# Routing matmuls of two blocks put together, and one small table moved in memory

## The chip, the cores and the metric

The kernel runs on one core of a Trainium2 chip. Its metric is the device time of one execution in microseconds (us), taken as the median of several runs. Five engines work side by side: TensorE (PE, matmuls; PEld are its weight loads), VectorE (DVE), ScalarE (ACT), GpSimd (POOL) and SyncE (SP, which only issues DMAs here).

## The reference, cut to what matters

The model is a stack of mixers, cross attentions and feed-forward layers over 256 tokens of width 1024. The change touches the two PEER layers. A PEER layer routes each token to 128 of 16,384 experts (8 heads with 16 picks each) and sums the gated expert outputs:

```python
cand = (s1[..., :, None] + s2[..., None, :])...          # two lists of 16 keys per head
top, pos = lax.top_k(cand, PEER_TOPK)
eid = i1 * N_KEYS + i2                                   # of the 16 picked pairs
g = jax.nn.softmax(top, axis=-1)...
act = jax.nn.gelu(jnp.einsum('td,ted->te', xb, u[eid]))
return jnp.einsum('te,ted->td', g * act, v[eid])
```

## The kernel before

Everything is computed transposed: features lie on the 128 partitions, the 256 tokens along the free axis. Expert weights aren't gathered. A layer multiplies all 16,384 rows of `u` (128 blocks of 128 experts), applies gelu, multiplies by a dense table of gates `gates[expert in block, block, token]` which is zero for experts not picked, and multiplies by all of `v` (128 blocks again).

**Weights.** Every weight block of 128 x 1024 floats is streamed by SP into a ring of two slots of two blocks (L656 to L660), then split in two parts whose products together give nearly full precision: ACT copies it, rounded, into `wH` (`split_high`, L540), DVE subtracts to get the rest `wL` (`split_low`, L551). There are `NBUF` = 4 buffers of each. The activations are split in the same way (`hnH`, `hnL`; `wgtH`, `wgtL`). One product is three matmuls (`product`, L796 to L798: high x high, high x low, low x high).

**One PEER layer on PE**, in the order of the code:

- `acts(i, c)`, the up product of block c: 8 chunks of 3 matmuls, so 24 matmuls of 256 columns, into PSUM bank c % 4. Weights `wH`, `wL` are the stationary operand; `hnH`, `hnL` stream through. 40 blocks (`AHEAD`) go first, while DVE still finds the top 16s.
- `tokens(i, j)`, the routing of four tokens: for each of the four one matmul of two one-hot tables of 128 columns (L1016) builds that token's column of `gates`. Each such float matmul stands in the trace as two passes, so a call is eight records of L1016. It writes PSUM bank 4 + j. There are 64 calls in a layer. Before the change each stands behind one up product: `acts`, `tokens`, `acts`, `tokens`, ... for blocks 40 to 103.
- up products of the last 24 blocks alone, then `outs(i, c)`, the down product of block c: 12 matmuls of 512 columns. Here the gated activations `wgtH`, `wgtL` are the stationary operand and the weights `wH`, `wL` stream. 128 blocks a layer, 3072 matmuls in the two layers.

**DVE** in the routing stretch: `rows(i, j)` makes the one-hot tables of four tokens (eight instructions, L1996 and L1997) in one half of `onehot`, whose two halves serve two calls; it waits until the `tokens` call two earlier has been done. Then comes `split_low` of one block, three blocks ahead of the one on PE. **ACT**: `acted(i, c)` applies gelu to the bank of block c (L1478), makes `wH` of block c + 4 (L540) and issues a DMA that parks the activations; `gated(i, j)` copies the routing bank into `gates` (L1488).

All of this order is written out by hand; there is no scheduler. The engines meet at semaphores (`u_done`, `w_low`, `onehots`, `g_done`, `g_read`).

**Places in memory.** Tiles are laid out in the order in which they are allocated. Of the matmul operands, counted in bytes within a partition modulo 256: `wH`, `wL`, `wgtH`, `wgtL` start at 128; `hnH`, `hnL` and the operands of most other products (`memH`, `ml_nH`, `ff_aH`, ...) at 64. Each step within these tiles that a matmul makes is a multiple of 512 bytes.

Of the kernel before, what the change touches and what calls it, by code (L numbers as in the profile page):

```python
# [18 lines left out]
P = 128  # L19
# [67 lines left out]
AHEAD = 40  # L87
POOLED = AHEAD + 3
# [227 lines left out]
def build_stacks(nc, x, mem, vecs, cst, w_stream, iw_w, sinks, rel_bias, c_cnt, c_neg, c_masks, c_bucket,  # L316
# [25 lines left out]
    with ExitStack() as ctx:  # L342
        def sb(name, shape, dt=F32):
            return ctx.enter_context(nc.sbuf_tensor(name, shape, dt))
# [4 lines left out]
        def stage(*wanted):  # L349

            with ExitStack() as scope:
                held = [scope.enter_context(nc.sbuf_tensor(name, [P] + list(shape), dt)) for name, shape, dt in wanted]
                return [t[tuple([slice(None)] * (len(w[1]) + 1))] for t, w in zip(held, wanted)]
# [70 lines left out]
        wH, wL = sb("wH", [P, NBUF, BLK], F32R), sb("wL", [P, NBUF, BLK], F32R)  # L424


        (sq,) = stage(("sq", [DC, T], F32))
        (onehot,) = stage(("onehot", [16, P], F32))
        act_in, wgtH, wgtL = stage(("act_in", [4, T], F32), ("wgtH", [2, T], F32R), ("wgtL", [2, T], F32R))
        sb("shared", [P, DC * T])  # L430
        small = sb("small", [P, 96])
        snk = sb("snk", [P, 16])

        hnH, hnL = sb("hnH", [P, DC, T], F32R), sb("hnL", [P, DC, T], F32R)
# [22 lines left out]
        def V(name, c):  # L457
            return vec[:, VOFF[name] + c:VOFF[name] + c + 1]
# [87 lines left out]
        def split_low(eng, b, i=0):  # L546

            if isinstance(i, int) and any(b in (r.start, r.stop) for r in pools):
                eng.wait_ge(w_low, b)
            eng.wait_ge(w_high, i * 4 + (b + 1))  # L550
            eng.tensor_tensor(wL[:, b % NBUF, :], raw(b), wH[:, b % NBUF, :].bitcast(F32),  # L551
                              ALU.subtract).then_inc(w_low, 1)

        def raw(b):
            return ring[:, b // 2 % SLOTS, b % 2 * BLK:(b % 2 + 1) * BLK]
# [212 lines left out]
        def _(pe):  # L768
# [24 lines left out]
            def product(dst, left, right, start, stop):  # L793

                (lh, ll), (rh, rl) = left, right
                pe.matmul(dst, lh, rh, start=start, stop=False, skip_group_check=True)  # L796
                pe.matmul(dst, lh, rl, start=False, stop=False, skip_group_check=True)  # L797
                return pe.matmul(dst, ll, rh, start=False, stop=stop, skip_group_check=True)  # L798
# [5 lines left out]
            def both(pair, *ix):  # L804

                return pair[0][ix], pair[1][ix]
# [160 lines left out]
            def peer(l):  # L967
# [21 lines left out]
                n0, b0 = NO[(p + "slotT", 0)], BNO[(p + "u", 0)]  # L989
# [3 lines left out]
                def evacuated(b):  # L993
                    pe.wait_ge(read_by[reader[held[b]]], rank[held[b]])

                def acts(i, c):
                    if isinstance(i, int) and 4 * i + c < BANKS:
                        evacuated(c)
                    else:
                        pe.wait_ge(u_read, i * 4 + (l * N_KEYS + c + 1 - BANKS))  # L1000
                    pe.wait_ge(w_low, i * 4 + (b0 + c + 1))
                    blk = both((wH, wL), FULL, (b0 + c) % NBUF)
                    for k in range(DC):
                        last = product(psum[c % BANKS][:, 0:T], both(blk, FULL, slice(k * P, (k + 1) * P)),
                                       both(hn, FULL, k), k == 0, k == DC - 1)
                    last.then_inc(u_done, 1)

                def tokens(i, j):
                    if not isinstance(i, int):
                        pe.wait_ge(g_read, i * 4 + (l * T // 4 + j + 1 - BANKS))  # L1010
                    elif j >= NT:
                        evacuated(BANKS + j)
                    pe.wait_ge(onehots, i * 4 + (l * T // 4 + j + 1))
                    for m in range(4):
                        k = (4 * j + m) % 8
                        last = pe.matmul(psacc[j][:, m * P:(m + 1) * P], onehot[:, k, :], onehot[:, 8 + k, :],  # L1016
                                         start=True, stop=True)
                    last.then_inc(g_done, 1)
# [26 lines left out]
                    last.then_inc(group_done, 1)  # L1045
                for j in range(2):
                    acts(0, AHEAD - 2 + j)
                for j in range(4):
                    acts(0, AHEAD + j)
                    tokens(0, j)  # L1050
                with pe.Fori(1, T // 16) as i:
                    for j in range(4):
                        acts(i, AHEAD + j)
                        tokens(i, j)
                with pe.Fori(0, (N_KEYS - AHEAD - T // 4) // 4) as i:
                    for j in range(4):
                        acts(i, AHEAD + T // 4 + j)
# [223 lines left out]
        def _(act):  # L1281
# [161 lines left out]
            def peer(l):  # L1443
# [26 lines left out]
                b0 = BNO[(p + "u", 0)]  # L1470
                assert fed[id(act)][0] == b0 + NBUF

                def acted(i, c):

                    act.wait_ge(u_done, i * 4 + (l * N_KEYS + c + 1))
                    if l or not isinstance(i, int) or 4 * i + c >= 2:
                        act.wait_ge(act_parked[c % 2], i * 32 + 16 * (l * N_KEYS // 2 + c // 2))
                    act.activation(act_out[:, c % 2, :], psum[c % BANKS][:, 0:T],  # L1478
                                   ACT.Gelu_apprx_tanh).then_inc(u_read, 1)
                    split_high(act, b0 + NBUF + c, i)  # L1480
                    act.wait_ge(u_read, i * 4 + (l * N_KEYS + c + 1))
                    act.dma_start(act_dram[bass.ds(i * 4 + c, 1)].rearrange("a p t -> p a t"),
                                  act_out[:, c % 2, :].unsqueeze(1)).then_inc(act_parked[c % 2], 16)

                def gated(i, j):

                    act.wait_ge(g_done, i * 4 + (l * T // 4 + j + 1))
                    act.activation(gates[:, :, bass.ds(i * 16 + 4 * j, 4)],  # L1488
                                   psacc[j][:, :].rearrange("p (t n) -> p n t", t=4), ACT.Copy).then_inc(g_read, 1)
# [35 lines left out]
                for buf in kv_parked:  # L1525
                    act.wait_ge(buf, 16 * 6)
                with act.Fori(0, T // 16) as i:
                    for j in range(4):
                        acted(i, AHEAD + j)
                        gated(i, j)  # L1530
                for j in range(4):
                    acts_back(0, j)
                with act.Fori(0, (N_KEYS - AHEAD - T // 4) // 4 - 1) as i:
# [201 lines left out]
        def _(dve):  # L1735
# [3 lines left out]
            def link(ins):  # L1739

                links[0] += 1
                ins.then_inc(chain_v, 1)
                dve.wait_ge(chain_v, links[0])
# [146 lines left out]
            def peer(l):  # L1890
# [3 lines left out]
                b0 = BNO[(p + "u", 0)]  # L1894
# [94 lines left out]
                def rows(i, j):  # L1989
                    if not isinstance(i, int) or j >= 2:  # L1990

                        dve.wait_ge(g_done, i * 4 + (l * T // 4 + j - 1))
                    for m in range(4):
                        k = (4 * j + m) % 8
                        tok = i * 16 + (4 * j + m)
                        dve.tensor_scalar(onehot[:, k, :], iota, slotT[:, 2, bass.ds(tok, 1)], None, ALU.is_equal)  # L1996
                        last = dve.tensor_scalar(onehot[:, 8 + k, :], iota, slotT[:, 1, bass.ds(tok, 1)],  # L1997
                                                 slotT[:, 0, bass.ds(tok, 1)], ALU.is_equal, ALU.mult)
                    last.then_inc(onehots, 1)
# [10 lines left out]
                    dve.tensor_tensor(wgtL[:, c % 2, :].unsqueeze(1), gates[:, bass.ds(i * 4 + c, 1), :],  # L2010
                                      wgtH[:, c % 2, :].bitcast(F32).unsqueeze(1), ALU.subtract).then_inc(wgt_low, 1)

                for j in range(4):
                    rows(0, j)
                    if j == 0:
                        split_low(dve, b0 + POOLED - 1)
                    split_low(dve, b0 + POOLED + j)
                with dve.Fori(1, T // 16) as i:
                    for j in range(4):
                        rows(i, j)  # L2020
                        split_low(dve, b0 + POOLED + j, i)
                with dve.Fori(0, (N_KEYS - AHEAD - T // 4) // 4 - 1) as i:
                    for j in range(4):
                        split_low(dve, b0 + POOLED + T // 4 + j, i)
# [114 lines left out]
            def gated(j):  # L2139

                link(dve.scalar_tensor_tensor(ev_z[:, j, :], ev_cu[:, j, 1:257], V("even_conv_w", 4 + j),
                                              ev_z[:, j, :], ALU.mult, ALU.add))
                link(dve.scalar_tensor_tensor(ev_z[:, j, :], ev_cu[:, j, 2:258], V("even_conv_w", 8 + j),
                                              ev_z[:, j, :], ALU.mult, ALU.add))
                link(dve.tensor_tensor(ev_b[:, j, :], ev_z[:, j, :], root_sb, ALU.mult))
                ps = take(("even_in", 4 + 3 * j + 2))
                dve.tensor_tensor(ycat[:, j, :], ps[:, 0:T], ev_b[:, j, :], ALU.mult).then_inc(read_by["dve"], 1)
# [456 lines left out]
```

## Time and profile before

| what | value |
|---|---|
| median of 3 runs | 2816.46 us (2809.95 to 2820.91) |
| the profiled execution | 2813.5 us, of which its span 2811.2 us |
| PE busy | 2714.5 us, 97% of the span |
| DVE, ACT, POOL busy | 2053.1, 1454.5, 177.8 us |
| routing stretch, layer 0 and 1 | 446 to 681 us and 1545 to 1780 us |
| the 24 up products behind it | 681 to 744 us and 1780 to 1844 us |
| down products | 744 to 1082 us and 1844 to 2181 us |

The span runs from the first to the last instruction that the profile shows; the other 2.3 us lie around it. PE's busy time counts overlapping matmuls once. A matmul's listed duration is longer than what it costs in a stream, since the next one starts while it drains: what counts is the distance from start to start, called pitch below.

### The profile page before, as it was taken

The numbers are of one execution on the slowest core, as the hardware profiler recorded it, in microseconds if no ns is written. First come the engines' busy times: TensorE is split into PE (matmuls) and PEld (weight loads), VectorE is DVE, ScalarE is ACT, GpSimd is POOL, SyncE is SP. The second block draws the span as 40 slices with busy tenths as digits, with TensorE's granted clock in tenths as the row PEclk, the third lists the DMA queues.
The fourth block names the chain that finished last, engine by engine and source line by source line (L and its number), as shares of the span: only waits on it lengthen the run. The fifth ranks groups of instructions, "written<-read, shape, count | busy, mean of one in ns | idle before, by whom it ended". The sixth has DMA issues, their size and how long they took to land.

```text
span 2811.2 us, 57248 instructions
## 1 busy us (share of the span) xinstructions
PE 2714.5 (97%) x19552; PEld 2544.1 (90%) x19552; DVE 2053.1 (73%) x4430; ACT 1454.5 (52%) x2378; POOL 177.8 (6%) x141
## 2 busy tenths in 40 slices
PE   7999999999999999989999999999999989999998
PEld 6999899999988888979998999988888889999998
DVE  8557997886566667876699888567776877666665
ACT  5455345444555555555544444455555565446544
POOL 0004000000000000000374000000000100000000
PEclk9999999999999999999999999999999999999999
DMA  5445566455766665424456555676666525563454
GB/s 190 176 157 184 204 215 213 174 182 195 261 242 242 242 242 179 149 78 165 165 182 217 191 172 183 218 258 242 242 242 242 187 81 182 190 230 117 177 184 178
DMA packets 140451, 546.19 MB, mean 194 GB/s; under 512 B 15784, under 2 KB 81592, under 8 KB 83616
## 3 DMA queue, kind: packets, MB, share of 16 engines
q1 hardware_dynamic: 63216, 455.38, 44.8%
q10 hardware_dynamic: 73728, 67.14, 7.4%
q0 software_dynamic: 3376, 21.88, 2.0%
q8 instruction: 87, 1.43, 0.2%
q14 instruction: 44, 0.36, 0.0%
HBM read 505.53 MB, written 40.91 MB: 194 GB/s over the span
## 4 chain that ended last, share of the span: by engine, by line
PE 78%; DVE 15%; DMA 2%; ACT 2%; issue 2%; DVEq 0%; ACTq 0%; SPq 0%
PE bank L796 23%; PE bank L797 23%; PE bank L798 23%; PE bank L1016 4%; DVE wL L551 4%; DMA ring<-in_w_stream 2%; PE bank L917 1%; ACT wH L540 1%; PE bank L937 1%; DVE pr_eq L1969 1%; DVE pr_eq L1971 1%; DVE pr_m L1973 1%; PE bank L928 1%; DVE pr_m L1924 0%; DVE pr_i L1924 0%
## 5 line engine op out<-in xcount | busy, mean ns | idle before, releaser
L551 DVE TENSOR_TENSOR wL<-ring,wH 128x1024 fp32r<-128x1024 f32 x809 | 988.1, 1224 | 605.5 <-ACT wH L540 602.5
L540 ACT ACTIVATE wH<-ring 128x1024 fp32r<-128x1024 f32 x864 | 907.3, 1055 | 423.2 <-DMA ring<-in_w_stream 252.6
L796 PE MATMUL bank<-hnH,wH 128*128 128x256 f32 x3528 | 1003.3, 284 | 34.5 <-DVE wL L551 26.6
L797 PE MATMUL bank<-hnL,wH 128*128 128x256 f32 x3528 | 984.0, 279 | 0.0
L798 PE MATMUL bank<-hnH,wL 128*128 128x256 f32 x3528 | 983.5, 279 | 0.0
L796 PEld LDWEIGHTS bank<-hnH,wH 128*128 128x128 f32 x3528 | 667.5, 189 | 45.7 <-issue 22.9
L797 PEld LDWEIGHTS bank<-hnL,wH 128*128 128x128 f32 x3528 | 667.2, 189 | 0.5 <-issue 0.2
L798 PEld LDWEIGHTS bank<-hnH,wL 128*128 128x128 f32 x3528 | 665.1, 189 | 0.0
L796 PE MATMUL bank<-wH,wgtH 128*128 128x512 f32 x1024 | 398.5, 389 | 0.3 <-DVE wgtL L2010 0.3
L798 PE MATMUL bank<-wH,wgtL 128*128 128x512 f32 x1024 | 398.4, 389 | 0.0
L797 PE MATMUL bank<-wL,wgtH 128*128 128x512 f32 x1024 | 398.3, 389 | 0.0
L1478 ACT ACTIVATE act_out<-bank 128x256 f32<-128x256 f32 x256 | 97.6, 381 | 339.0 <-PE bank L798 280.1
L1502 ACT ACTIVATE wgtH<-gates 128x256 fp32r (+1 forms) x256 | 106.9, 418 | 252.1 <-PE bank L798 251.9
L796 PEld LDWEIGHTS bank<-wH,wgtH 128*128 128x128 f32 x1024 | 192.2, 188 | 40.6 <-issue 0.7
L798 PEld LDWEIGHTS bank<-wH,wgtL 128*128 128x128 f32 x1024 | 192.2, 188 | 39.9
L797 PEld LDWEIGHTS bank<-wL,wgtH 128*128 128x128 f32 x1024 | 192.2, 188 | 39.7
L1997 DVE TENSOR_SCALAR onehot<-con,slotT 128x128 f32<-128x128 f32 x512 | 174.1, 340 | 0.0
L551 POOL TENSOR_TENSOR wL<-ring,wH 128x1024 fp32r<-128x1024 f32 x55 | 141.8, 2598 | 68.9 <-DVE wL L551 41.2
L1996 DVE TENSOR_SCALAR onehot<-con,slotT 128x128 f32<-128x128 f32 x512 | 143.1, 280 | 0.0
L1016 PE MATMUL bank<-onehot 128*128 128x128 f32 x1024 | 134.9, 274 | 0.0
L1016 PEld LDWEIGHTS bank<-onehot 128*128 128x128 f32 x1024 | 124.8, 191 | 0.0
L2010 DVE TENSOR_TENSOR wgtL<-gates,wgtH 128x256 fp32r<-128x256 f32 x256 | 107.6, 420 | 8.8 <-ACT wgtH L1502 8.4
(411 smaller groups left out, 3535.3 us busy)
## 6 DMA issues: line engine op xcount, KB each, us to landing
ring<-in_w_stream SPq DMA_DIRECT2D x432, 1024.0 KB, 4.9
act_parked<-act_out ACTq DMA_DIRECT2D x256, 128.0 KB, 3.0
act_in<-act_parked ACTq DMA_DIRECT2D x256, 128.0 KB, 2.7
sw_bias<-in_c_swa POOLq DMA_DIRECT2D x1, 4096.0 KB, 15.7
relb_rows<-rel_table POOLq DMA_DIRECT2D x1, 2048.0 KB, 10.0
h_parked<-h POOLq DMA_DIRECT2D x2, 1024.0 KB, 6.3
h_back<-h_parked POOLq DMA_DIRECT2D x2, 1024.0 KB, 6.2
od_relb<-relb_rows POOLq DMA_DIRECT2D x2, 1024.0 KB, 7.4
```

What stands on the lines that cost most here:

```text
L540: eng.activation(wH[:, b % NBUF, :], raw(b), ACT.Copy).then_inc(w_high, 1)
L551: eng.tensor_tensor(wL[:, b % NBUF, :], raw(b), wH[:, b % NBUF, :].bitcast(F32), ALU.subtract).then_inc(w_low, 1)
L796: pe.matmul(dst, lh, rh, start=start, stop=False, skip_group_check=True)
L797: pe.matmul(dst, lh, rl, start=False, stop=False, skip_group_check=True)
L798: return pe.matmul(dst, ll, rh, start=False, stop=stop, skip_group_check=True)
L917: last = pe.matmul(ps[:, 0:span], qs[c][:, tt * P:(tt + 1) * P], ks[c][:, 0:span], start=(c == 0), stop=(c == len(qs) - 1))
L1016: last = pe.matmul(psacc[j][:, m * P:(m + 1) * P], onehot[:, k, :], onehot[:, 8 + k, :], start=True, stop=True)
L1478: act.activation(act_out[:, c % 2, :], psum[c % BANKS][:, 0:T], ACT.Gelu_apprx_tanh).then_inc(u_read, 1)
L1502: act.activation(wgtH[:, c % 2, :].unsqueeze(1), gates[:, bass.ds(i * 4 + c, 1), :], ACT.Copy).then_inc(wgt_high, 1)
L1996: dve.tensor_scalar(onehot[:, k, :], iota, slotT[:, 2, bass.ds(tok, 1)], None, ALU.is_equal)
L1997: last = dve.tensor_scalar(onehot[:, 8 + k, :], iota, slotT[:, 1, bass.ds(tok, 1)], slotT[:, 0, bass.ds(tok, 1)], ALU.is_equal, ALU.mult)
L2010: dve.tensor_tensor(wgtL[:, c % 2, :].unsqueeze(1), gates[:, bass.ds(i * 4 + c, 1), :], wgtH[:, c % 2, :].bitcast(F32).unsqueeze(1), ALU.s ...
```

## The change

Three loops are rewritten so that the work of two neighbouring blocks is paired, on PE, ACT and DVE alike. PE now does two up products and then two routing calls; ACT does gelu and split of two blocks and then copies two routing banks; DVE makes the one-hot tables of two calls and then splits two blocks. Nothing is added or removed, and every wait keeps its value.

Apart from that, `small` (128 x 96 floats, 384 bytes a partition) is allocated before the `shared` tiles, no longer behind them. So `sq`, `onehot`, `act_in`, `wgtH` and `wgtL` move up by 384 bytes: `wgtH` and `wgtL` now start at 0 modulo 256, so 128 bytes from `wH` and `wL` where there was no difference. `small` takes the old start of `shared`; nothing else moves.

```diff
         wH, wL = sb("wH", [P, NBUF, BLK], F32R), sb("wL", [P, NBUF, BLK], F32R)
+        small = sb("small", [P, 96])
         (sq,) = stage(("sq", [DC, T], F32))
         (onehot,) = stage(("onehot", [16, P], F32))
         act_in, wgtH, wgtL = stage(("act_in", [4, T], F32), ("wgtH", [2, T], F32R), ("wgtL", [2, T], F32R))
         sb("shared", [P, DC * T])
-        small = sb("small", [P, 96])
...
                 with pe.Fori(1, T // 16) as i:
-                    for j in range(4):
+                    for j in (0, 2):
                         acts(i, AHEAD + j)
+                        acts(i, AHEAD + j + 1)
                         tokens(i, j)
+                        tokens(i, j + 1)
...
                 with act.Fori(0, T // 16) as i:
-                    for j in range(4):
+                    for j in (0, 2):
                         acted(i, AHEAD + j)
+                        acted(i, AHEAD + j + 1)
                         gated(i, j)
+                        gated(i, j + 1)
...
-                for j in range(4):
+                for j in (0, 2):
                     rows(0, j)
+                    rows(0, j + 1)
                     if j == 0:
                         split_low(dve, b0 + POOLED - 1)
                     split_low(dve, b0 + POOLED + j)
+                    split_low(dve, b0 + POOLED + j + 1)
                 with dve.Fori(1, T // 16) as i:
-                    for j in range(4):
+                    for j in (0, 2):
                         rows(i, j)
+                        rows(i, j + 1)
                         split_low(dve, b0 + POOLED + j, i)
+                        split_low(dve, b0 + POOLED + j + 1, i)
```

The first round of PE's loop, written out ahead of it, is changed in the same way.

On PE, in the loop of the routing stretch of layer 0, these rows stand before at the end of one up product (REGISTER_ALU rows only compute what the next wait compares with; `x4` are the four tokens of a call):

```order
L798 MATMUL bank<-hnH,wL 128x256
L1010 REGISTER_ALU
L1013 REGISTER_ALU
L1016 MATMUL bank<-onehot 128x128 x4
L1000 REGISTER_ALU
L1001 REGISTER_ALU
L796 MATMUL bank<-hnH,wH 128x256
```

Now, at the end of the second up product of a pair (the lines have moved by one):

```order
L799 MATMUL bank<-hnH,wL 128x256
L1011 REGISTER_ALU
L1014 REGISTER_ALU
L1017 MATMUL bank<-onehot 128x128 x4
L1011 REGISTER_ALU
L1014 REGISTER_ALU
L1017 MATMUL bank<-onehot 128x128 x4
L1001 REGISTER_ALU
L1002 REGISTER_ALU
L797 MATMUL bank<-hnH,wH 128x256
```

The second call has come up directly behind the first one, and the up product that stood between them has gone ahead of both; PE changes from products to routing and back half as often.

On DVE, in the loop of the same stretch, the end of one call's one-hot tables and what follows before:

```order
L1996 ISA
L1996 TENSOR_SCALAR onehot<-con,slotT 128x128
L1997 ISA
L1997 TENSOR_SCALAR onehot<-con,slotT 128x128
L550 REGISTER_ALU
L551 TENSOR_TENSOR wL<-ring,wH 128x1024
L1992 REGISTER_ALU
```

And now, at the end of the second call of a pair:

```order
L2003 ISA
L2003 TENSOR_SCALAR onehot<-con,slotT 128x128
L2004 ISA
L2004 TENSOR_SCALAR onehot<-con,slotT 128x128
L551 REGISTER_ALU
L552 TENSOR_TENSOR wL<-ring,wH 128x1024
L551 REGISTER_ALU
L552 TENSOR_TENSOR wL<-ring,wH 128x1024
L1999 REGISTER_ALU
```

The split that stood between the two calls has moved behind the second one, so sixteen one-hot instructions now run ahead of two splits.

## Rows read from the trace of the kernel before

**Rows 1.** The page: span, busy time, the chain that ended last, one DMA issue

```profile
span 2811.2 us, 57248 instructions
PE 2714.5 (97%) x19552; PEld 2544.1 (90%) x19552; DVE 2053.1 (73%) x4430; ACT 1454.5 (52%) x2378; POOL 177.8 (6%) x141
PE 78%; DVE 15%; DMA 2%; ACT 2%; issue 2%; DVEq 0%; ACTq 0%; SPq 0%
...
ring<-in_w_stream SPq DMA_DIRECT2D x432, 1024.0 KB, 4.9
```

**Rows 2.** Windows: busy (count) of PE, PEld, DVE, ACT, POOL; clock; DMA share; GB/s

```profile
446.00:681.00 235.00, 235.00 (x2048) 235.00 (x2047) 193.01 (x569) 116.35 (x192) 0.00 (x0) 1.00 0.52 182
682.00:742.00 60.00, 60.00 (x532) 60.00 (x531) 27.96 (x25) 30.12 (x47) 0.00 (x0) 1.00 0.73 241
760.00:1080.00 320.00, 320.00 (x1413) 265.00 (x1412) 224.08 (x354) 173.89 (x237) 0.54 (x1) 1.00 0.68 244
```

**Rows 3.** Waits in 446 to 681 us: total, times, longest

```profile
ACT act_out L1478 <- PE bank L798: 118.5, 64, 1.9
DVE wL L551 <- ACT wH L540: 42.3, 64, 2.4
```

**Rows 4.** Timeline of PE in the routing stretch (start, us): two blocks, three routing calls

```profile
472.14 0.28 PE L798 MATMUL bank<-hnH,wL 128*128 128x256 f32 x1
472.25 1.06 PE L1016 MATMUL bank<-onehot 128*128 128x128 f32 x8
473.07 0.37 PE L796 MATMUL bank<-hnH,wH 128*128 128x256 f32 x1
473.27 0.28 PE L797 MATMUL bank<-hnL,wH 128*128 128x256 f32 x1
...
475.77 0.28 PE L798 MATMUL bank<-hnH,wL 128*128 128x256 f32 x1
475.89 1.05 PE L1016 MATMUL bank<-onehot 128*128 128x128 f32 x8
476.70 0.36 PE L796 MATMUL bank<-hnH,wH 128*128 128x256 f32 x1
476.90 0.28 PE L797 MATMUL bank<-hnL,wH 128*128 128x256 f32 x1
...
479.49 0.28 PE L798 MATMUL bank<-hnH,wL 128*128 128x256 f32 x1
479.61 1.06 PE L1016 MATMUL bank<-onehot 128*128 128x128 f32 x8
```

**Rows 5.** Timeline of PE: six transposes of L1044 between two up products

```profile
437.64 0.81 PE L1044 MATMUL bank<-con,pr_m 128*128 128x128 f32 x6
438.21 0.37 PE L796 MATMUL bank<-hnH,wH 128*128 128x256 f32 x1
438.42 0.28 PE L797 MATMUL bank<-hnL,wH 128*128 128x256 f32 x1
```

**Rows 6.** Timeline of PE: the first routing call of layer 1 and its neighbours

```profile
1545.47 0.28 PE L798 MATMUL bank<-hnH,wL 128*128 128x256 f32 x1
1545.58 1.05 PE L1016 MATMUL bank<-onehot 128*128 128x128 f32 x8
1546.39 0.36 PE L796 MATMUL bank<-hnH,wH 128*128 128x256 f32 x1
1546.59 0.28 PE L797 MATMUL bank<-hnL,wH 128*128 128x256 f32 x1
...
1549.18 0.28 PE L798 MATMUL bank<-hnH,wL 128*128 128x256 f32 x1
```

**Rows 7.** Timeline of DVE, one block of the routing stretch

```profile
473.82 1.23 DVE L551 TENSOR_TENSOR wL<-ring,wH 128x1024 fp32r<-128x1024 f32 x1 [0.61 <-ACT wH L540]
474.96 0.28 DVE L1996 TENSOR_SCALAR onehot<-con,slotT 128x128 f32<-128x128 f32 x1
...
476.52 0.34 DVE L1997 TENSOR_SCALAR onehot<-con,slotT 128x128 f32<-128x128 f32 x1
```

**Rows 8.** Timeline of ACT, one block of the routing stretch

```profile
472.45 0.38 ACT L1478 ACTIVATE act_out<-bank 128x256 f32<-128x256 f32 x1 [1.83 <-PE bank L798]
472.73 1.05 ACT L540 ACTIVATE wH<-ring 128x1024 fp32r<-128x1024 f32 x1
473.68 0.59 ACT L1488 ACTIVATE gates<-bank 128x512 f32 x1
```

**Rows 9.** Timeline of PE: `memH`, `memL` stationary and weights streaming, 512 columns; fifteen starts apart

```profile
128.02 0.39 PE L796 MATMUL bank<-wH,memH 128*128 128x512 f32 x1
...
131.45 0.39 PE L796 MATMUL bank<-wH,memH 128*128 128x512 f32 x1
```

**Rows 10.** Timeline of PE: the same with `ml_nH`, `ml_nL`; five starts apart

```profile
2273.01 0.40 PE L796 MATMUL bank<-wH,ml_nH 128*128 128x512 f32 x1
...
2274.18 0.39 PE L798 MATMUL bank<-wH,ml_nL 128*128 128x512 f32 x1
```

**Rows 11.** Chain of waits: sixteen passes of plain float attention matmuls, 256 columns

```profile
171.94 3.45 PE bank L917 x16
```

**Rows 12.** Window in the first feed-forward layer, up products of 256 columns

```profile
2395.00:2455.00 60.00, 60.00 (x511) 60.00 (x511) 39.68 (x63) 29.31 (x44) 0.00 (x0) 1.00 0.51 188
```

More of the change, by code:

```diff
@@ L1047, in peer @@
                     acts(0, AHEAD - 2 + j)
-                for j in range(4):
+                for j in (0, 2):
                     acts(0, AHEAD + j)
+                    acts(0, AHEAD + j + 1)
                     tokens(0, j)
+                    tokens(0, j + 1)
                 with pe.Fori(1, T // 16) as i:
-                    for j in range(4):
+                    for j in (0, 2):
                         acts(i, AHEAD + j)
+                        acts(i, AHEAD + j + 1)
                         tokens(i, j)
+                        tokens(i, j + 1)
                 with pe.Fori(0, (N_KEYS - AHEAD - T // 4) // 4) as i:
@@ L2017, in peer @@
                     split_low(dve, b0 + POOLED + j)
+                    split_low(dve, b0 + POOLED + j + 1)
                 with dve.Fori(1, T // 16) as i:
-                    for j in range(4):
+                    for j in (0, 2):
                         rows(i, j)
+                        rows(i, j + 1)
                         split_low(dve, b0 + POOLED + j, i)
+                        split_low(dve, b0 + POOLED + j + 1, i)
                 with dve.Fori(0, (N_KEYS - AHEAD - T // 4) // 4 - 1) as i:
```

## The prediction

> **What bounds the kernel now.** I began with the page: PE is busy for 97% of the span and holds 78% of the chain that ended last [rows 1]. So what PE does in a stretch, and at what pitch, sets the time there. Next I looked at the stretches that the change touches, by windows: in the routing stretch, behind it and in the down products PE is busy for every microsecond of the window and its clock is granted in full [rows 2]. The list of waits in the routing stretch confirms it from the other side: ACT waits for PE 64 times, 118.5 us in all, DVE waits for ACT 64 times, 42.3 us, and no row has PE waiting [rows 3]. A change of order there can save only what PE itself loses: at the change between the two kinds of matmul, or in the pitch.
>
> The timeline gives the pitch, and this is where the reader should look closely [rows 4]. In one block the last 22 steps take 475.77 - 473.27 = 2.50 us, 0.1136 us a step; in the next 479.49 - 476.90 = 2.59 us, 0.1177 us. Same instruction, same tiles, full clock. Over the whole stretch the two alternate, and a run of up products without routing keeps one of them: 60 us behind the routing hold 532 matmuls, of which two or three straddle the edges, so 60/529.5 = 0.1133 us [rows 2]; a feed-forward stretch holds 511 in 60 us, 0.1180 us [rows 12]. So a stream of such products has two steady pitches, and an interruption decides in which one it goes on.
>
> **The change, term by term.** PE executes the same 128 x 8 routing passes, 3072 up matmuls and 3072 down matmuls. Three things can differ.
>
> *Changes between the two kinds.* Of 128 passages from products to routing and back, 64 go. What is one worth? From the start of a routing call to the second up matmul behind it 473.27 - 472.25 = 1.02 us pass [rows 4]: eight passes and one up step of 0.1136, leaving 0.906 us for the passes. The nearest passes of the same size are six transposes: 438.42 - 437.64 = 0.78 us with one up step of 0.118, so 0.662/6 = 0.110 us [rows 5]. At that rate eight take 0.88 us and the passage costs 0.026 us; if a routing pass takes 0.113 us by itself, it costs nothing. The odd look of the first up matmul (its start is listed 0.2 us ahead of the second) is mostly the record of an instruction that waits for its weights. So the term lies between 0 and -64 x 0.026 = -1.7 us; I take the middle, -0.8 us.
>
> *The pitch of the up products.* Half of the 128 routing blocks are slow. A slow block costs 24 x (0.1177 - 0.1136) = 0.10 us more. If all become fast the term is 64 x -0.10 = -6.4 us. If all become slow it is +6.4 us, and since a stream keeps its pitch, the 24 up products behind the routing of each layer would go slow too: 48 x 0.10 = +4.8, together +11.2 us. Which? In both layers the product behind the first routing call is slow (22 steps in 1549.18 - 1546.59 = 2.59 us in layer 1 [rows 6]), then fast, slow, fast. So a product is slow behind calls with even j, fast behind odd ones. The new order always comes out of an odd call. If what decides is in the call just executed (its half of `onehot`, its bank), every pair goes fast. If a call flips a state that the stream carries, two calls flip it twice, and it stays as it was, which is fast: the product ahead of the first call runs fast in both layers. Both readings give -6.4 us. Only if a row of sixteen passes acts as a single flip do fast and slow pairs alternate, term 0. I take -6.4.
>
> *The 384 bytes.* The down products run at 320/(1413 - 2.5) = 0.2269 us for 512 columns [rows 2]: twice 0.1133, so the same time per column as the best pitch of 256 columns, though operands lie 64 bytes apart modulo 256 there and 0 here. I read this as the floor of this kind of matmul; an address can then only keep or lose it. What a loss looks like: with `memH` stationary, 64 bytes from the streaming weights, 15 steps take 131.45 - 128.02 = 3.43 us, 0.2287 us [rows 9]; with `ml_nH` 5 steps take 1.17 us, 0.234 us [rows 10]. For 3072 matmuls these are +5.5 and +22 us. No row has a distance of 128. I take 0: nearer to the 0 of before by whole multiples of 128, and by the only long stream of this shape; both ends stay in the range. The other tiles that move are read by DVE, ACT and DMA, or against each other (`onehot`), where no distance changes; `sq` meets `con` in two matmuls a norm. No cost.
>
> Here a rule speaks against this part of the change. With the two tiles above, 0.2287 against 0.2269 us, only the operands and their distance differ [rows 2, 9]. The Trainium skill, "SBUF — State Buffer", section "Who interferes with whom", gives PE two independent read ports, one for the streaming operand and one for weight loads, and says that PE never waits on anyone; by that a distance between them has no price, and the sum has 0 here, as I took. The rows differ by 2 ns, so I don't lean on it.
>
> **What must hide the rest.** The pairs make other engines wait differently; counted from the start of a pair on PE, up products end at 2.8 and 5.6 us, routing calls at 6.5 and 7.3. DVE may begin the next pair's one-hot tables at 6.5; a call takes 476.86 - 474.96 = 1.9 us [rows 7], so both are made by 10.3, needed at 12.9 and 13.8. Two splits of 1.23 us follow. The second needs `wH` from ACT, which begins when the product ending at 10.1 is done and takes 0.28 + 1.05 us [rows 8], so it ends near 12.7; PE needs these two blocks at 17.4 and 21.9 us. ACT has 3.8 us of work in 7.3. A slot of the weight ring becomes free up to a microsecond or two later and lands 4.9 us after its issue [rows 1], by 16.4 to 17.6, for blocks that ACT starts to split at 17.4 to 20.2. The cover is 1 us at its thinnest, on ACT, with some ten more between that and PE. If it were gone, a late microsecond per pair would cost 64 us; nothing points there.
>
> **Sum.** -0.8 - 6.4 + 0 = -7.2 us against the profiled execution's 2813.5: 2806.3, say 2806 us. The median of the runs shown is 3 us above that execution (2809.95 to 2820.91), so a median after of 2806 to 2810 would agree. A measurement can tell from no change about 0.5%, 14 us; the forecast is about half of that.
>
> **Rivals.**
> - *Pairs alternate*: one flip per row of sixteen passes. For it: the eight passes of one call flip the pitch whichever block they follow. -0.8 us, 2812 to 2813 us.
> - *The distance of 128 bytes costs*: it ends on the other side. For it: distance mattered in the two rows above, and nothing was measured at 128. Against it: two distances share one floor per column. 2812 us at 0.2287 us a step, 2828 at 0.234 (with the pitch gain). Slower by over 0.5% from 0.2338 us a step on; without the pitch gain from 0.2318.
> - *The routing stretch goes slow throughout*: +11.2 - 0.8, so 2824 us. Rows 6 and the order of calls speak against it.
> - *The feed-forward layers change pitch*: they run at 0.118 us now [rows 12], two layers of 44 x 24 and 8 x 66 matmuls, 3168 in all, and their stream starts anew when operands arrive. Fast would give 3168 x (0.1180 - 0.1133) = -15 us, with the sum above 2791. Nothing in the change reaches them; only different arrival could.
> - *The down products drop below what I call the floor.* Sixteen passes of plain floats take 3.45 us, 0.2156 us for as many array columns [rows 11], 0.0113 less than a down matmul. If the 0 distance were what holds the down products up, 128 bytes could give 3072 x 0.0113 = -35 us: 2772 us. The Trainium skill, "TensorE: Matmul & The Clock Gate", "Back-to-back issue gap", has N / 2.4 + 2.5 ns between matmuls, 215.8 ns for 512 columns: the same place, as an estimate. Against it: 64 bytes give the same per column, and an up stream at fast pitch keeps exactly that.
>
> **Chances.** Forecast 0.39; pairs alternate 0.17; distance costs 0.20; routing slow 0.09; feed-forward changes 0.07; below the floor 0.08. The range 2796 to 2824 leaves out the last one, most of the one before it and the upper parts of the two slow ones, about 0.2; the forecast's own range is 2802 to 2811. Faster by over 0.5% (under 2799): the last two, and 0.05 from the forecast's lower edge, 0.20. Slower (over 2828): the upper end of the distance rival and of the slow stretch, 0.11. Within: 0.69.
>
> **What would show it.** In the profile after: L1017 in rows of sixteen; every block of the routing stretch with 22 steps in 2.50 us; the stretch from first routing call to last up product shorter by about 3.6 us in each layer; down products at 0.2269 us; no row with PE waiting in the stretch. The prediction is wrong if the 2.59 us blocks remain, if a down step moves by 2 ns or more, or if DVE's splits or one-hot tables appear as what PE waits for.

## The result and the profile after

The kernel became slower. Ten runs of it have a median of 2826.16 us (2821.10 to 2833.85), ten runs of the kernel before on the same chip 2811.02 us (2805.99 to 2820.91); the ratio is 1.0055, 95% interval 1.0041 to 1.0069. The forecast was 2806 us with a range of 2796 to 2824, so both the sign and the range missed. The profiled execution after took 2824.1 us, that of before 2813.5. Two executions among the experiments further down ran far slower than all others (3350.03 us in the layout with distance 64, 5461.62 us in the one with a gap of 256 bytes); the ratios given there leave them out.

The page of after (span, busy time and instructions) reads much like [rows 1]; of the engines PE moved most.

```profile
span 2821.9 us, 57248 instructions
PE 2726.3 (97%) x19552; PEld 2538.5 (90%) x19552; DVE 2054.5 (73%) x4430; ACT 1459.8 (52%) x2378; POOL 179.3 (6%) x141
```

PE is busy 11.8 us longer with the same 19552 instructions, and the span grew by 10.7 us, so PE's idle time did not grow: 95.6 us against 96.7. The chain that ended last goes through PE for 68% of the span instead of 78%, but no longer idle time of PE goes with that. Some instructions of PE come more slowly, then. Which ones is a question for windows. Here are windows of the kernel after: routing stretch of layer 0, up products behind it, down products of layers 0 and 1, down products of the first feed-forward layer, `ff_a` streaming (columns as in [rows 2]).

```profile
446.00:674.00 228.00, 228.00 (x1989) 228.00 (x1987) 190.24 (x566) 116.84 (x188) 0.00 (x0) 1.00 0.54 183
682.00:742.00 60.00, 60.00 (x532) 60.00 (x531) 27.96 (x25) 30.20 (x47) 0.00 (x0) 1.00 0.72 243
760.00:1080.00 320.00, 320.00 (x1378) 259.46 (x1378) 222.50 (x345) 169.61 (x230) 0.54 (x1) 1.00 0.66 237
1870.00:2190.00 320.00, 319.75 (x1371) 256.99 (x1370) 220.08 (x342) 168.69 (x229) 0.00 (x0) 1.00 0.67 237
2475.00:2532.00 57.00, 55.36 (x487) 55.19 (x487) 36.35 (x46) 30.11 (x39) 0.00 (x0) 1.00 0.61 214
```

And windows of the kernel before that [rows 2] did not have: the same routing window, down products of layer 1, the same feed-forward products.

```profile
446.00:674.00 228.00, 228.00 (x1987) 228.00 (x1986) 189.17 (x562) 112.72 (x186) 0.00 (x0) 1.00 0.52 182
...
1860.00:2180.00 320.00, 319.72 (x1411) 264.40 (x1410) 224.56 (x354) 173.97 (x236) 0.57 (x1) 1.00 0.67 244
2460.00:2517.00 57.00, 55.08 (x468) 54.90 (x467) 35.09 (x46) 29.86 (x38) 0.00 (x0) 1.00 0.57 205
```

Read the counts. In the routing stretch 1989 matmuls fit where 1987 did: nothing gained. Behind it 532 stand against 532 in [rows 2]. In the down products of layer 0 only 1378 fit where 1413 did [rows 2], in layer 1 1371 where 1411 did, with PE busy for all or nearly all of the window and the clock granted in full in all of them. Busy time over the count less 2.5 at the window's edges gives 0.2269 us before and 0.2326 and 0.2337 us after; one matmul more or less at the edges is 0.0002 us. The feed-forward stretch went the other way: 55.36/484.5 = 0.1143 us after, 55.08/465.5 = 0.1183 before.

The first and the last down matmul of each layer give the loss without edges. Timeline of PE after:

```profile
743.80 0.39 PE L797 MATMUL bank<-wH,wgtH 128*128 128x512 f32 x1
...
1100.50 0.40 PE L799 MATMUL bank<-wH,wgtL 128*128 128x512 f32 x1
...
1849.06 0.39 PE L797 MATMUL bank<-wH,wgtH 128*128 128x512 f32 x1
...
2207.62 0.40 PE L799 MATMUL bank<-wH,wgtL 128*128 128x512 f32 x1
```

The same four of before:

```profile
744.34 0.39 PE L796 MATMUL bank<-wH,wgtH 128*128 128x512 f32 x1
...
1092.29 0.39 PE L798 MATMUL bank<-wH,wgtL 128*128 128x512 f32 x1
...
1843.44 0.39 PE L796 MATMUL bank<-wH,wgtH 128*128 128x512 f32 x1
...
2191.98 0.39 PE L798 MATMUL bank<-wH,wgtL 128*128 128x512 f32 x1
```

Layer 0 took 347.95 us and takes 356.70, layer 1 took 348.54 and takes 358.56: +8.75 and +10.02, together +18.8 us. That is more than the whole span lost. The other 8 us came back in stretches that the change does not reach, such as the feed-forward one above: by the rows just shown and the two spans 0.5 us ahead of the first down product (743.80 against 744.34), 2.6 us between the two streams of them and 4.9 us behind.

The other half of the change did what its diff says. In the timeline of PE, routing stretch of layer 0 after, routing stands in rows of sixteen, and the blocks between them come in pairs of one pitch, as [rows 4] had single blocks:

```profile
456.31 1.95 PE L1017 MATMUL bank<-onehot 128*128 128x128 f32 x16
458.01 0.37 PE L797 MATMUL bank<-hnH,wH 128*128 128x256 f32 x1
458.22 0.28 PE L798 MATMUL bank<-hnL,wH 128*128 128x256 f32 x1
...
463.44 0.28 PE L799 MATMUL bank<-hnH,wL 128*128 128x256 f32 x1
463.56 1.95 PE L1017 MATMUL bank<-onehot 128*128 128x128 f32 x16
465.26 0.37 PE L797 MATMUL bank<-hnH,wH 128*128 128x256 f32 x1
465.46 0.28 PE L798 MATMUL bank<-hnL,wH 128*128 128x256 f32 x1
...
470.88 0.28 PE L799 MATMUL bank<-hnH,wL 128*128 128x256 f32 x1
471.00 1.95 PE L1017 MATMUL bank<-onehot 128*128 128x128 f32 x16
```

Of 48 products in a pair the last 46 steps take 463.44 - 458.22 = 5.22 us, 0.1135 us each; in the next pair 470.88 - 465.46 = 5.42 us, 0.1178. Fast pair, slow pair, and so on: the rival "pairs alternate".

### The profile page after: what moved, and what is told of

Same layout as the page of the kernel before. It is cut to its first block, busy times and chain, and to the rows that moved or that the text cites. A ratio compares the mean times of both kernels' runs of the same rounds, so it can differ in the third digit from the quotient of the medians.

```text
span 2821.9 us, 57248 instructions
## 1 busy us (share of the span) xinstructions
PE 2726.3 (97%) x19552; PEld 2538.5 (90%) x19552; DVE 2054.5 (73%) x4430; ACT 1459.8 (52%) x2378; POOL 179.3 (6%) x141
## 4 chain that ended last, share of the span: by engine, by line
PE 68%; DVE 16%; DMA 5%; ACT 5%; issue 4%; POOL 2%; SPq 0%; ACTq 0%; DVEq 0%
PE bank L797 20%; PE bank L798 19%; PE bank L799 19%; DVE wL L552 6%; DMA ring<-in_w_stream 5%; PE bank L1017 4%; ACT wH L541 3%; POOL wL L552 2%; PE bank L918 1%; PE bank L938 1%; DVE ff_u L1777 1%; DVE ff_f L2093 1%; PE bank L929 1%; ACT ff_aH L1579 1%; DVE ff_g L2084 0%
## 5 line engine op out<-in xcount | busy, mean ns | idle before, releaser
L797 PE MATMUL bank<-wH,wgtH 128*128 128x512 f32 x1024 | 404.3, 395 | 0.3 <-DVE wgtL L2017 0.3
L799 PE MATMUL bank<-wH,wgtL 128*128 128x512 f32 x1024 | 404.2, 395 | 0.0
L798 PE MATMUL bank<-wL,wgtH 128*128 128x512 f32 x1024 | 404.2, 395 | 0.0
L1017 PE MATMUL bank<-onehot 128*128 128x128 f32 x1024 | 124.6, 275 | 0.0
```

## The experiments

All of them keep the arithmetic of the reference. Distances below are the address of the streamed operand less that of the loaded one, modulo 256 bytes, as the tiles are allocated: down products before 0, after 128; up products before and after 192.

**The pairing alone.** The order of after, with the tile `small` back where it was.

```
 (after's pairing on PE, ScalarE and VectorE)
-        small = sb("small", [P, 96])
         (sq,) = stage(("sq", [DC, T], F32))
...
         sb("shared", [P, DC * T])
+        small = sb("small", [P, 96])
         snk = sb("snk", [P, 16])
```

> The pairing alone, small where it was. Theory A (the address of the gated activations is the whole loss, the pairing is worth nothing): down products back at 348 to 349 us a layer, routing pitch fast, fast, slow, slow, ratio 0.998 to 1.001. Theory B (the pairing disturbs something the trace has not shown, such as the parking or the ring): slower by 0.2% or more with the down products at 348 us.

Measured: 2810.13 us against 2809.72, ratio 1.0000 [0.9988, 1.0012], as theory A had it. Its windows (routing, up products behind, down products, all of layer 0):

```profile
446.00:674.00 228.00, 228.00 (x1989) 228.00 (x1988) 191.49 (x569) 117.72 (x190) 0.00 (x0) 1.00 0.55 184
681.00:741.00 60.00, 60.00 (x532) 60.00 (x531) 27.96 (x25) 30.19 (x48) 0.00 (x0) 1.00 0.71 243
758.00:1078.00 320.00, 319.43 (x1409) 264.07 (x1408) 222.32 (x352) 173.40 (x235) 0.54 (x1) 1.00 0.68 243
```

The routing stretch holds after's 1989, the down products run at 319.43/1406.5 = 0.2271 us. The pairing is worth nothing that these times can tell.

**The move alone.** The kernel before, with `small` ahead of the shared tiles.

```
+        small = sb("small", [P, 96])
         (sq,) = stage(("sq", [DC, T], F32))
...
         sb("shared", [P, DC * T])
-        small = sb("small", [P, 96])
```

> The 384 bytes alone, the order of work as before. Theory A: down products 356 to 359 us a layer instead of 348, so 16 to 20 us, ratio 1.004 to 1.008, all of the loss. Theory B: the loss needs both parts, ratio under 1.003.

Measured: 2829.68 us against 2809.72, ratio 1.0067 [1.0047, 1.0087]: the loss of after, in before's order. Windows: up products behind the routing of layer 0, down products of layers 0 and 1.

```profile
682.00:742.00 60.00, 60.00 (x512) 60.00 (x511) 26.74 (x24) 29.16 (x46) 0.00 (x0) 1.00 0.69 235
762.00:1082.00 320.00, 320.00 (x1379) 259.48 (x1378) 221.87 (x344) 169.57 (x230) 0.54 (x1) 1.00 0.66 238
...
1873.00:2193.00 320.00, 318.25 (x1370) 257.76 (x1369) 220.21 (x342) 168.50 (x229) 0.57 (x1) 1.00 0.67 237
```

The down products take 320/1376.5 = 0.2325 us. The move has the whole loss: theory A again. In the first row the up products came out of layer 0's routing slow (60/509.5 = 0.1178), though the order of calls was before's, where they came out fast [rows 2]: the pitch in which a layer starts can differ.

**Other distances.** Two more layouts in before's order. The first moves `small` and `snk` (448 bytes together: distance of the down products 64), the second `snk` alone (64 bytes: distance 192).

```
+        small = sb("small", [P, 96])      (first layout only)
+        snk = sb("snk", [P, 16])
         (sq,) = stage(("sq", [DC, T], F32))
...
         sb("shared", [P, DC * T])
-        small = sb("small", [P, 96])      (first layout only)
-        snk = sb("snk", [P, 16])
```

> Small and snk (384 and 64 bytes) ahead of the shared tiles: wgtH and wgtL start at 64 modulo 256, just as memH does against the same weights. Theory C (the distance from the streaming weights modulo 256 sets the pitch): 0.2287 us a down matmul as with memH, 351 us a layer, about 5.5 us slower than before in both layers together, ratio 1.002. Theory D (any place but the old one costs the same): 357 us a layer, ratio 1.006.

> Snk alone (64 bytes) ahead of the shared tiles: wgtH and wgtL start at 192 modulo 256, 64 bytes on the other side of the weights. Theory C with a distance that counts in both directions alike: 351 us a layer, ratio 1.002. Theory C with a sign: anything between 348 and 360 us, but not that of e3. Theory D: 357 us.

Measured: 2814.26 us (ratio 1.0009 [0.9991, 1.0028]) and 2838.82 us (1.0101 [1.0077, 1.0126]). Windows of the first: routing and down products of layer 0, routing of layer 1.

```profile
448.00:676.00 228.00, 228.00 (x1964) 228.00 (x1964) 187.38 (x558) 111.86 (x185) 0.00 (x0) 1.00 0.51 178
...
767.00:1087.00 320.00, 319.45 (x1396) 261.83 (x1395) 222.39 (x349) 171.22 (x232) 0.54 (x1) 1.00 0.67 241
1559.00:1787.00 228.00, 228.00 (x2012) 227.82 (x2011) 192.17 (x568) 114.60 (x189) 0.00 (x0) 1.00 0.53 184
```

Windows of the second: down products of layer 0, routing of layer 1.

```profile
764.00:1084.00 320.00, 320.00 (x1374) 256.43 (x1373) 221.55 (x343) 169.16 (x229) 0.54 (x1) 1.00 0.66 238
1565.00:1793.00 228.00, 228.00 (x1964) 228.00 (x1963) 187.36 (x559) 112.57 (x185) 0.00 (x0) 1.00 0.52 180
```

The down products take 319.45/1393.5 = 0.2292 us at distance 64, close to the step of [rows 9], where the distance is 64 too, and 320/1371.5 = 0.2333 us at 192. So theory C holds, with a sign: 64 bytes on one side cost less than 64 on the other. The ratio of the first, expected at 1.002, has an interval that holds both 1.002 and 1; what shows its loss is the pitch. The routing windows hold a second finding. Where before has 1987 matmuls in 228 us, there are 1964 or 2012 here: all blocks slow, or all fast. With the one-hots at 64 modulo 256 a routing call leaves the pitch as it was (slow throughout layer 0, fast throughout layer 1); at 0 (after) and 128 (before) each row of calls turns it. With them at 192 the stream goes slow and stays so: in layer 1 the last 70 steps ahead of the first call take 1563.95 - 1556.01 = 7.94 us, 0.1134 us each, and 22 steps behind it 1567.67 - 1565.08 = 2.59 us, as in the rest of the window. Layer 0 comes in slow, has two fast blocks behind the first two calls and is slow from the third on.

**Distance or place?** In the runs so far the gated activations change their place as well as their distance. So: `small` ahead of the weight tiles too, which moves both operands together; and `iww`, 256 bytes, ahead of the shared tiles.

```
+        small = sb("small", [P, 96])      (first layout)
         wH, wL = sb("wH", [P, NBUF, BLK], F32R), sb("wL", [P, NBUF, BLK], F32R)
+        iww = sb("iww", [P, DC, 8])       (second layout)
         (sq,) = stage(("sq", [DC, T], F32))
```

> The order of before; the two constant tiles now lie ahead of the weight tiles too, so weight tiles and gated activations move together by 128 bytes modulo 256: both lie at 0, their distance is 0 as in before. If the distance between the streamed and the loaded operand sets the pitch (theory 1), the down products run at 226.7 ns as in before, 348 us a layer, and the time is before's (2806 to 2816 us). If the place of the gated activations by itself does (0 is bad, 128 good: theory 2), they run at 232 to 233 ns, 357 us a layer, as after the change, and the time is 2825 to 2833 us. The up products then have their activations 64 bytes after the weights instead of 192; what that makes of their pitch is not known, and is read from the stretch behind the routing tokens (65.41 us for 23 passes at 0.1136 us, 67.96 at 0.118).

> The order of before; one constant tile of 256 bytes moved ahead of the shared tiles, so that gated activations and one-hots move by 256 bytes: modulo 256 nothing changes. Theory 1 with the distance counted modulo 256: down products at 226.7 ns, 348 us a layer, time 2806 to 2816 us, and the up products alternate as in before. If the distance counts modulo 512 or as such: another pitch than 226.7, by the cases so far 229 to 233 ns, 352 to 357 us a layer, time 2818 to 2833 us.

Measured: 2826.20 us (ratio 1.0042 [1.0026, 1.0059]) and 2811.27 us (0.9981 [0.9960, 1.0001]). Windows of the first: routing and down products of layer 0, feed-forward.

```profile
449.00:677.00 228.00, 228.00 (x1964) 228.00 (x1963) 186.82 (x557) 111.88 (x185) 0.00 (x0) 1.00 0.51 178
...
767.00:1087.00 320.00, 319.82 (x1411) 264.53 (x1410) 222.87 (x352) 173.42 (x235) 0.54 (x1) 1.00 0.69 243
...
2470.00:2525.00 55.00, 54.08 (x460) 53.90 (x459) 34.04 (x44) 29.18 (x38) 0.00 (x0) 1.00 0.59 211
```

Down products of layer 0 in the second:

```profile
768.00:1088.00 320.00, 319.97 (x1412) 264.62 (x1412) 223.50 (x352) 173.41 (x236) 0.54 (x1) 1.00 0.69 243
```

Both have the down products back, at 0.2271 and 0.2270 us. So the distance decides, not the place, and it counts modulo 256: a shift of 256 changes nothing, one of 128 does. The products of [rows 9] say the same in the first layout: `memH` stays where it was, but the weights move, so its distance goes from 64 to 192, and fifteen steps take 131.81 - 128.31 = 3.50 us, 0.2333 us each instead of 0.2287, the figure of the down products at 192. The first layout is slow for another reason: the products of 256 columns now have the distance 64, and all their long streams run at 0.1178 to 0.1182 us, with no fast block left in the routing window (1964 matmuls). Short streams can still be fast: in the same trace 70 steps with `od_hH` and `od_hL` streaming, at distance 64 too, take 1112.60 - 1104.66 = 7.94 us, 0.1134 us each. The theory of the distance held for the down products; the time it was given with did not, because what the up products would do had been left open.

**Is the fast pitch of the up products a matter of distance too?** Four layouts in before's order move the normalized activations or the weights: activations at 128 (distance 0); the same with the one-hots at 64; activations at 0 (distance 128); and weights and gated activations at 192, so that all products of 256 columns have the distance 128.

```
+        vec = sb("vec", [P, NVEC])        (first: distance 0)
+        rb = sb("rb", [32, 8])
         hnH, hnL = sb("hnH", [P, DC, T], F32R), sb("hnL", [P, DC, T], F32R)
...
-        snk = sb("snk", [P, 16])          (third: distance 128)
         hnH, hnL = sb("hnH", [P, DC, T], F32R), sb("hnL", [P, DC, T], F32R)
+        snk = sb("snk", [P, 16])
...
+        snk = sb("snk", [P, 16])          (fourth: all at 128)
         wH, wL = sb("wH", [P, NBUF, BLK], F32R), sb("wL", [P, NBUF, BLK], F32R)
```

The second has `small` and `snk` ahead of the shared tiles and a gap of 64 bytes ahead of `wgtH`; 64 bytes are made room for in two small tiles of the set-up.

> The order of before; two constant tiles moved ahead of the normalized activations, which now lie 0 instead of 192 bytes (modulo 256) from the weight tiles of the up products; gated activations and one-hots stay. If the two pitches of the up products (0.1133 and 0.118 us) are the same effect of distance as in the down products, the slow pitch should be gone: routing stretches of 236 to 237 us instead of 241.3, the feed-forward products at 0.1133 (their activations are these too), and a time 2790 to 2803 us. If the pitch is a state that the routing calls set, apart from the distance: 241 us again and 2806 to 2816 us. Down products 348 us by both.

> The order of before; the one-hots at 64 modulo 256 (where an earlier layout left the pitch of the up products as it was across routing calls, in both layers), and, by a gap of 64 bytes inside the shared region, the gated activations at 128 as in before. The normalized activations come to lie at 128, 0 from the weight tiles. Theory 1: down products 348 us a layer. If the place of the one-hots decides whether a routing call changes the pitch: no alternation in the routing stretch, each layer all fast (238.4 us) or all slow (244.3 us) by the state it starts in. Time 2800 to 2812 us. If the one-hots' place has nothing to do with it: alternation as in before, 241.3 us and 2806 to 2816 us.

> The order of before; one constant tile of 64 bytes moved behind the normalized activations, which now lie at 0 modulo 256, so their distance from the weight tiles of the up products is 128 instead of 192; the gated activations stay at distance 0. With what the other runs gave for these products of 256 columns (distance 192: 0.1133 or 0.118; 64: 0.118 alone; 0: 0.120 alone), a distance of 128 either has one pitch alone or two. If 128 is another slow one (0.118 to 0.1205, the rule that every distance but one costs): routing stretches 244 to 248 us, time 2816 to 2832. If it is the one at which the floor of 0.1133 is kept: routing stretches 236 to 238.5 us, time 2790 to 2805. Down products 348 us by both.

> The order of before; one constant tile of 64 bytes moved ahead of the weight tiles, so that weight tiles, gated activations and one-hots lie at 192 modulo 256 and the distance of every product of 256 columns is 128 (normalized activations, memory, feed-forward and attention outputs alike). Down products at distance 0: 348 us. If 128 is a slow distance for the 256-column products, feed-forward stretches of 64.5 us or more each and routing at 244 us or more, time 2825 to 2850. If 128 keeps the floor, feed-forward 59.8 us each, routing 236 to 238.5 us, time 2785 to 2800.

Measured: 2831.01 us (1.0062 [1.0039, 1.0086]), 2833.05 (1.0060 [1.0036, 1.0083]), 2834.73 (1.0073 [1.0049, 1.0097]) and 2846.53 us (1.0105 [1.0068, 1.0142]). Windows of the first: up products behind the routing, down products, feed-forward.

```profile
693.00:753.00 60.00, 60.00 (x502) 60.00 (x501) 26.73 (x24) 28.26 (x44) 0.00 (x0) 1.00 0.68 230
774.00:1094.00 320.00, 320.00 (x1414) 264.97 (x1413) 223.93 (x354) 173.91 (x237) 0.54 (x1) 1.00 0.68 244
...
2489.00:2544.00 55.00, 55.00 (x487) 55.00 (x487) 34.03 (x42) 29.56 (x38) 0.00 (x0) 1.00 0.61 219
```

The up products of the second:

```profile
690.00:750.00 60.00, 60.00 (x502) 60.00 (x501) 26.56 (x24) 28.53 (x44) 0.00 (x0) 1.00 0.70 231
```

Routing stretch of the third:

```profile
451.00:679.00 228.00, 228.00 (x1936) 228.00 (x1935) 184.03 (x548) 110.39 (x183) 0.00 (x0) 1.00 0.50 177
```

Up products behind the routing, down products and feed-forward of the fourth:

```profile
694.00:754.00 60.00, 60.00 (x503) 60.00 (x502) 26.49 (x24) 28.60 (x44) 0.00 (x0) 1.00 0.71 230
776.00:1096.00 320.00, 320.00 (x1413) 265.00 (x1412) 224.13 (x354) 174.09 (x236) 0.54 (x1) 1.00 0.69 244
...
2494.00:2549.00 55.00, 55.00 (x461) 55.00 (x460) 32.74 (x40) 27.99 (x37) 0.00 (x0) 1.00 0.60 208
```

The down products of layer 0 stay at 0.2267 to 0.2269 us, whatever else moves; in layer 1 of the third and fourth PE waited once, some 2 us, for a split. But a distance of 0, best for them, is worst for the up products: 60/499.5 = 0.1201 us. At 128 they take 60/500.5 = 0.1199 in the fourth and 60/505.5 = 0.1187 in a feed-forward window of the third (2395 to 2455 us, 508 matmuls): two pitches again, both slow. My hope in the first and second, and the better branch of the third and fourth, failed; the time of the third lies 3 us above its worse branch too. The second cannot say what the one-hots' place does, since at distance 0 there is one pitch only, with nothing to turn. The down products of the feed-forward, whose distance the first leaves at 192, run fast throughout the window (55/484.5 = 0.1135); that gives back part of what the products with `hnH` and `hnL` lose there, not all.

No layout that I ran beats the kernel before; the gap of 256 bytes has an interval that still holds 1, and should, since it changes no distance modulo 256.

## Why the prediction was wrong

**The 384 bytes: the step that failed.** The prediction took 0, "nearer to the 0 of before by whole multiples of 128, and by the only long stream of this shape". Measured: +18.8 us. It lies inside the ends that the step gave (+5.5 and +22); the choice between them was wrong. Two arguments carried the choice and both fell. That two kinds of matmul share one time per column at different distances I read as a floor that an address could hardly touch; in fact, of the four distances run, 0 is the best for 512 columns and the worst for 256, 192 is the only one at which long streams of 256 columns held 0.1133, and before has 0 for the down and 192 for the up products. And "multiples of 128" was a guess at the modulus: 128 costs nearly as much as 192, and a shift by 256 is as good as none. The sentence in the rival, that nothing was measured at 128, was the one to follow: where a stream of 3072 matmuls changes to a distance that no row shows, the nearest evidence was [rows 9], a loss at another distance. [rows 10], the upper end, came from a tile at the same distance of 64 as [rows 9], so its 0.234 us is something other than this distance; that it lay near the truth was luck. Two of the signs that the prediction named for being wrong stand in the trace: blocks of the slow pitch remain, and a down step moved by more than 2 ns.

Beside that step the prediction weighed a rule. Rows of before and after, 0.2269 against 0.2326 us with PE busy throughout and its order untouched, speak against it, and the move alone shows it. The Trainium skill, "SBUF — State Buffer", "Who interferes with whom", gives the two operands of PE independent read ports; by that the sum had 0 here, and the measurement decides: in this kernel the distance between the two has a price. Whether the ports themselves collide no run here can tell.

**The pitch of the up products** (-6.4 us, forecast): a second step that failed, it gave nothing. The kernel after has fast and slow pairs in turn, and the one with the pairing alone the same count in the routing window, so a row of sixteen passes turns the pitch once, as a row of eight does. The forecast counted calls; with the one-hots where these kernels have them, what counts is the interruption. This was the first rival, and its size (no gain) was right.

**Changes between the two kinds** (-0.8, between 0 and -1.7): from the first of the transposes to the first up matmul behind the last routing call layer 0 took 678.96 - 437.64 = 241.32 us before ([rows 5] has the start) and 678.41 - 437.31 = 241.10 after, so -0.22 us, and the same in layer 1: about -0.4 us. The two ends, before (the row of after is cut by the window's edge behind three of the six transposes):

```profile
678.96 0.37 PE L796 MATMUL bank<-hnH,wH 128*128 128x256 f32 x1
```

and after:

```profile
437.31 0.49 PE L1045 MATMUL bank<-con,pr_m 128*128 128x128 f32 x3
...
678.41 0.37 PE L797 MATMUL bank<-hnH,wH 128*128 128x256 f32 x1
```

A passage costs less than the middle that I took, 0.4/64 = 0.007 us.

**The cover held.** Waits of the kernel after, 446 to 678 us (total, times, longest):

```profile
ACT act_out L1483 <- PE bank L799: 106.7, 61, 2.2
DVE onehot L2003 <- PE bank L1017: 32.2, 29, 1.2
DVE wL L552 <- ACT wH L541: 4.0, 16, 1.0
ACT wH L541 <- DMA ring<-in_w_stream: 4.0, 1, 4.0
```

No row has PE waiting. DVE's wait moved from ACT's half of the split, 42.3 us in [rows 3], to the end of a routing call, as foreseen: it may begin the next pair's tables when the first call of a row is done. Its timeline after shows the first table and the split behind the last:

```profile
464.77 0.29 DVE L2003 TENSOR_SCALAR onehot<-con,slotT 128x128 f32<-128x128 f32 x1 [0.94 <-PE bank L1017]
...
468.40 1.22 DVE L552 TENSOR_TENSOR wL<-ring,wH 128x1024 fp32r<-128x1024 f32 x1
```

From the pair's start at 458.01 the tables begin at 6.8 us (forecast 6.5) and are made by 10.4 (10.3); PE needs them at 471.00, 13.0 (12.9). One slot of the ring came 4 us late, and PE did not feel it.

**Rivals and range.** The rival that the down products drop below what was called the floor is out: in none of the twelve kernels do they run under 0.2267 us. The Trainium skill, "TensorE: Matmul & The Clock Gate", "Back-to-back issue gap", gives N / 2.4 + 2.5 ns as the gap of an isolated matmul, for 512 columns 215.8 ns; the down products stayed 11 ns above it at best in the runs here.

Two rivals came true together: no gain in pitch, and a price on the distance. Each had a chance of its own and the range was built from one at a time, though nothing made them exclusive; the distance rival's upper figure, 2828 us, still had the pitch gain of 6.4 us in it. With its own lines the sum would be 2813.5 - 0.4 + 18.8 = 2831.9 for the profiled execution. That one took 2824.1, the move alone 2829.7 in the median; the remaining 8 us lie in stretches the change doesn't reach, among them the feed-forward, whose change of pitch the prediction had as a rival of its own. What made these streams start at another pitch stays open.

## What to carry to other kernels

When an edit moves a tile that PE reads, work out the distance between the streamed and the loaded operand before and after, for every product that uses it, and give a distance that no row shows at least the loss of the nearest one that costs; here 128 bytes of distance cost 18.8 us. Separate an edit in order from an edit in place before pricing them, and when two rivals do not exclude each other, give their sum a chance. Here a steady pitch that alternated with interruptions was a state of the stream: more work per interruption meant fewer turns, not the better pitch.

## What the runs showed of the hardware that was not expected

- Down products (512 columns, gated activations loaded, weights streamed) by distance modulo 256: 0: 0.2267 to 0.2271 us; 64: 0.2292; 128: 0.2325 to 0.2337; 192: 0.2333. Moving both operands together, or one by 256, changes nothing. Distances between these four were not run.
- Products of 256 columns (weights loaded, activations streamed): 192: 0.1133 or 0.1178; 64: 0.1178 to 0.1182, with short streams at 0.1134; 128: 0.1187 or 0.1199; 0: 0.1201. Why the two kinds have different best distances stays open.
- At 192 the pitch is a state that the stream carries. What a row of routing passes did to it went with where the one-hot tables lay: they turned it at 0 and 128 modulo 256 and left it at 64; at 192 layer 1 came in fast, went slow at the first call and stayed slow, and layer 0 was slow from its third call on. Whether the place of the tables counts there or their distance from other tiles no run separates, and what sets the state in which a layer starts is open.
